# Half of two gates' k-tiles as seven-product blocks in merge chunks 2 to 4

**Profile.** How to read it: one execution, slowest core, us unless ns; L and a number is a source line. 1 busy time by engine, 2 the same in 40 slices (tenths; PEclk the granted TensorE clock), 3 DMA queues, 4 the chain that set the end, 5 groups by cost and what they waited for, 6 DMA issues and landing times.

```text
span 1168.5 us, 14507 instructions
## 1 busy us (share of the span) xinstructions
PE 1160.8 (99%) x5307; PEld 966.2 (83%) x5307; DVE 731.7 (63%) x906; ACT 546.2 (47%) x670; POOL 43.8 (4%) x37
## 2 busy tenths in 40 slices
PE   8999999999999999999999999999999999999998
PEld 7788888888888888888888888888888888888887
DVE  6686578576576576567567555665556456555653
ACT  6565445445444544545535544435434443543432
POOL 1110000000010010000000000000000000000000
PEclk9999999999999999999999999999999999999999
DMA  9998789658568578587677696477549546755870
GB/s 336 322 274 292 260 283 332 212 182 297 186 210 308 193 251 290 182 269 255 203 260 229 246 287 206 156 229 262 183 158 300 181 165 218 256 208 200 282 242 36
DMA packets 147613, 275.85 MB, mean 236 GB/s; under 512 B 9389, under 2 KB 32613, under 8 KB 147568
## 3 DMA queue, kind: packets, MB, share of 16 engines
q1 hardware_dynamic: 135488, 258.31, 66.0%
q10 hardware_dynamic: 11600, 16.87, 4.6%
q0 software_dynamic: 480, 0.07, 0.0%
HBM read 251.34 MB, written 26.24 MB: 238 GB/s over the span
## 4 chain that ended last, share of the span: by engine, by line
PE 99%; DMA 0%; DVE 0%; issue 0%
PE acc L1362 32%; PE acc L1370 32%; PE acc L1366 32%; PE side L1401 1%; PE side L1393 0%; PE side L1417 0%; PE side L1426 0%; PE side L1428 0%; PE side L1424 0%; PE side L1402 0%; DMA cst<-in_consts_dram 0%; PE side L1449 0%; PE acc L1456 0%; PE acc L1341 0%; PE side L1476 0%; PE side L1478 0%
## 5 line engine op out<-in xcount | busy, mean ns | idle before, releaser
L871 DVE TENSOR_TENSOR w_lo<-w_raw,w_hi 128x1024 fp32r<-128x1024 f32 x407 | 495.9, 1222 | 373.0 <-ACT w_hi L551 372.1
L551 ACT ACTIVATE w_hi<-w_raw 128x1024 fp32r<-128x1024 f32 x407 | 429.8, 1060 | 539.6 <-PE acc L1370 527.2
L1362 PE MATMUL acc<-w_hi,hT_hi 128*128 128x512 f32 x1148 | 308.3, 390 | 0.0
L1366 PE MATMUL acc<-w_lo,hT_hi 128*128 128x512 f32 x1148 | 306.9, 389 | 0.0
L1370 PE MATMUL acc<-w_hi,hT_lo 128*128 128x512 f32 x1148 | 306.9, 389 | 0.0
L1366 PEld LDWEIGHTS acc<-w_lo,hT_hi 128*128 128x128 f32 x1148 | 215.5, 188 | 45.0
L1370 PEld LDWEIGHTS acc<-w_hi,hT_lo 128*128 128x128 f32 x1148 | 215.5, 188 | 44.8
L1362 PEld LDWEIGHTS acc<-w_hi,hT_hi 128*128 128x128 f32 x1148 | 214.2, 188 | 44.3 <-issue 0.9
L1362 PE MATMUL acc<-w_hi,mT_hi 128*128 128x512 f32 x252 | 67.5, 389 | 0.0
L1366 PE MATMUL acc<-w_lo,mT_hi 128*128 128x512 f32 x252 | 67.4, 389 | 0.0
L1370 PE MATMUL acc<-w_hi,mT_lo 128*128 128x512 f32 x252 | 67.3, 389 | 0.0
(11 more groups left out here) (191 smaller groups left out, 586.2 us busy)
## 6 DMA issues: line engine op xcount, KB each, us to landing
w_raw<-in_w_in_dram SPq DMA_DIRECT2D x142, 1024.0 KB, 6.3
w_raw<-in_w_mem_kv_dram SPq DMA_DIRECT2D x16, 1024.0 KB, 6.0
w_raw<-in_w_out_dram SPq DMA_DIRECT2D x16, 1024.0 KB, 5.3
w_raw<-in_w_proj_a_dram SPq DMA_DIRECT2D x12, 1024.0 KB, 5.0
w_raw<-in_w_proj_m_dram SPq DMA_DIRECT2D x8, 1024.0 KB, 5.0
w_raw<-in_w_proj_b_dram SPq DMA_DIRECT2D x8, 1024.0 KB, 5.0
turned_oz<-group SPq DMA_DIRECT2D x44, 128.0 KB, 4.7
group<-turned_oz SPq DMA_DIRECT2D x11, 512.0 KB, 4.2
```

The lines of the kernel that those rows point to most:

```text
L551: act.activation(whi[:, s % RING], raw[:, slot, UK * (s % 2):UK * (s % 2) + UK], ACT.Copy)\
L871: dve.tensor_tensor(wlo[:, s % RING], raw[:, (s // 2) % RING, UK * (s % 2):UK * (s % 2) + UK], whi[:, s % RING].bitcast(F32), ALU.subtract ...
L1362: pe.matmul(banks[t][:], x_pair[0][:, k + j, toks[t]], whi[:, s % RING, j], start=first and j == 0, stop=False)
L1366: pe.matmul(banks[t][:], x_pair[0][:, k + j, toks[t]], wlo[:, s % RING, j], start=False, stop=False)
```

**Starting point.**

| What | Value |
|---|---|
| median time, 3 runs | 1170.31 us |
| span of the profiled execution | 1168.5 us |
| TensorE busy | 1160.8 us (99%) |
| VectorE busy | 731.7 us (63%) |
| ScalarE busy | 546.2 us (47%) |
| TensorE's granted clock | 9 in each of the 40 slices |
| chain that ended last | TensorE 99% |

**Computes.**

```python
h = _rmsnorm(x, norm_g[l])
proj = h @ w_in[l]
qa, ka, va, za, qb, kb, vb, zb, fb, qm, zm, gl = _split_cols(proj, IN_WIDTHS)
...
ua = (oa * jax.nn.silu(za)) @ w_proj_a[l]
ub = (ob * jax.nn.silu(zb)) @ w_proj_b[l]
um = (om * jax.nn.silu(zm)) @ w_proj_m[l]

g = jax.nn.sigmoid(gl.reshape(B, S, N_BRANCH, D_MODEL) + b_gate[l])
merged = g[:, :, 0] * ua + g[:, :, 1] * ub + g[:, :, 2] * um
x = x + (merged @ w_out[l]).astype(x.dtype)
```

**Modification.** In merge chunks 2 to 4 (`n` of 1 to 3), two of the three gates are computed together. For k-tiles 0 to 7 they go through four blocks, each of two k-tiles, two token tiles and two gates: seven products of three matmuls stand in for eight. Sums of token tiles are made once, during merge chunk 1, and sums of weight tiles are made by VectorE in every block. The block's products have four units (`q` of 0 to 3) with 1, 2, 2 and 2 products. For k-tiles 8 to 15 the two gates have eight ordinary units, which stand between the blocks. A chunk so has 46 units instead of 38, with the same loads in bytes. After the last block VectorE folds the products into the two gates (`fold_products`). `mix_last` now stands after the `lo` of units 3 and 4, and TensorE calls `chunk_free(c + 1)` at unit 3. The turn and the split of the merged rows move to later units. The first merge chunk and the rest of the kernel keep their units.

```diff
-L_MERGEDT = 6
+L_MERGEDT = 10
...
-U_MERGEDT = 4
-U_MERGED_SPLIT = (13, 14)
+U_MERGEDT = 24
+U_MERGED_SPLIT = (34, 35)
+U_MIX = (3, 4)
+U_TOKEN_SUMS = (22, 28)
+U_FOLD = (21, 22, 23, 25, 26, 27, 28)
...
+S_BLOCKS = 4
+PAIR_C = 8
+PAIR_UNITS = []
+PAIR_LOADS = []
+for kind, at, run in (("s", 0, 4), ("c", 0, 2), ("s", 1, 4), ("c", 0, 2), ("s", 2, 4), ("c", 1, 1), ("s", 3, 4),
+                      ("c", 1, 3)):
+    for q in range(run):
+        if kind == "s":
+            if q == 0:
+                PAIR_LOADS.append(("s", 0, 2 * at))
+            PAIR_UNITS.append(("s", at, q, len(PAIR_LOADS) - 1))
+        else:
+            k = PAIR_C + UK * sum(u[0] == "c" and u[1] == at for u in PAIR_UNITS)
+            if k % LK == 0:
+                PAIR_LOADS.append(("c", at, k))
+            PAIR_UNITS.append(("c", at, k, PAIR_LOADS.index(("c", at, k // LK * LK))))
+PAIR_LEN = len(PAIR_UNITS)
+PAIR_S_END = max(i for i, u in enumerate(PAIR_UNITS) if u[0] == "s") + 1
+PAIR_U = PAIR_LEN + CU + sum(PROJ_K) // UK
+LOADS = MERGE_U // 2
...
+PAIR_END = [max(s for s in range(PAIR_U) if pair_load(s) == i) for i in range(LOADS)]
...
+    token_sums = [m[:, 8:16].rearrange("p (h b j) s -> p h b j s", h=2, b=4)
+                  .rearrange("p h b j (i s) -> p h b (j i) s", i=2) for m in mT]
+    fold = [part(0, 512), part(512, 512)]
...
+
+    p1, p3, p5, p7 = side
...
+                        kind, gate, k = PAIR_LOADS[i]
+                        if kind == "c":
+                            load(gate_pair[:, :, gate, CW:], c, k, slot)
+                        else:
+                            sp.dma_start(raw[:, slot, 0::2], gate_pair[:, k:k + 2, 0, CW:][:, :, bass.ds(c, CW)])\
+                                .then_inc(load_in[slot], 16)
+                            sp.dma_start(raw[:, slot, 1::2], gate_pair[:, k:k + 2, 1, CW:][:, :, bass.ds(c, CW)])\
+                                .then_inc(pair_in[slot // 2], 16)
...
+            def hi_pair(u0, n, s, lc):
+
+                ld = pair_load(s)
+                slot = ld % RING
+                act.wait_ge(load_in[slot], 16 * lc[slot] + 16 * (ld // RING + 1))
+                if s >= RING:
+                    act.wait_ge(unit_used, u0 + s - RING + 1)
+                else:
+                    act.wait_ge(unit_used, u0 + last_use(s, PAIR_U) - PAIR_U + 1)
+                if s < PAIR_LEN and PAIR_UNITS[s][0] == "s":
+                    kind, j, q, ld = PAIR_UNITS[s]
+                    act.wait_ge(pair_in[slot // 2], 32 * (n - 1) + 16 * (j // 2) + 16)
+                    if q == 0:
+                        act.activation(whi[:, s % RING, 0], raw[:, slot, 0], ACT.Copy).then_inc(hi_done, 1)
+                        return
+                    if q == 2:
+                        act.wait_ge(t13_done, S_BLOCKS * (n - 1) + j + 1)
+                    if q == 3:
+                        act.wait_ge(t4_done, S_BLOCKS * (n - 1) + j + 1)
+                    first = 0 if q == 2 else 2
+                else:
+                    first = UK * (s % 2) if s >= PAIR_LEN else PAIR_UNITS[s][2] % LK
+                act.activation(whi[:, s % RING], raw[:, slot, first:first + UK], ACT.Copy).then_inc(hi_done, 1)
+
+            def merge(n):
+                lc = [base[s] + n * merge_l[s] for s in range(RING)]
+                u0 = merge_start(m0, n)
...
             def mix_last(n, t, c):
 
-                dve.wait_ge(unit_used, m0 + n * MERGE_U + MERGE_U)
+                dve.wait_ge(unit_used, merge_start(m0, n + 1))
                 dve.wait_ge(gate_tanh, 6 * n + 6)
...
+            def sum_tokens(h):
+
+                dve.wait_ge(scores_done, 2 * GROUPS)
+                if h:
+                    dve.wait_ge(ts_lo, h)
+                a = part(0, 1024).rearrange("p (b k s) -> p b k s", b=4, k=2)
+                for t in range(TT):
+                    hi, lo_ = (x[:, 4 * h:4 * h + 4, t * P:(t + 1) * P].rearrange("p (k b) s -> p b k s", b=2)
+                               for x in hT)
+                    dve.tensor_tensor(a[:, 2 * t:2 * t + 2], hi.bitcast(F32), lo_.bitcast(F32), ALU.add)\
+                        .then_inc(token_sum, 1)
+                a11, a12, a21, a22 = (part(256 * b, 256) for b in range(4))
+                dve.wait_ge(token_sum, 6 * h + 2)
+                dve.tensor_tensor(a22, a21, a22, ALU.add).then_inc(token_sum, 1)
+                dve.tensor_tensor(a21, a11, a21, ALU.subtract).then_inc(token_sum, 1)
+                dve.wait_ge(token_sum, 6 * h + 4)
+                dve.tensor_tensor(a11, a22, a11, ALU.subtract).then_inc(token_sum, 1)
+                dve.wait_ge(token_sum, 6 * h + 5)
+                dve.tensor_tensor(a12, a12, a11, ALU.subtract).then_inc(token_sum, 1)
+
+            def token_sums_lo(h):
+                dve.wait_ge(ts_hi, h + 1)
+                hi, lo_ = (x[:, h].rearrange("p b k s -> p (b k s)") for x in token_sums)
+                dve.tensor_tensor(lo_, part(0, 1024), hi.bitcast(F32), ALU.subtract).then_inc(ts_lo, 1)
...
+            def lo_pair(u0, n, s):
+
+                ld = pair_load(s)
+                r = raw[:, ld % RING]
+                if s < PAIR_LEN and PAIR_UNITS[s][0] == "s":
+                    kind, j, q, ld = PAIR_UNITS[s]
+                    if q == 0:
+                        dve.wait_ge(hi_done, u0 + s + 1)
+                        dve.tensor_tensor(wlo[:, s % RING, 0], r[:, 0], whi[:, s % RING, 0].bitcast(F32), ALU.subtract)\
+                            .then_inc(lo_done, 1)
+                        return
+                    if q == 2:
+
+                        done = S_BLOCKS * (n - 1) + j + 1
+                        dve.wait_ge(lo_done, u0 + s)
+                        dve.tensor_tensor(r[:, 0:2], r[:, 1::2], r[:, 0:2], ALU.subtract).then_inc(t13_done, 1)
+                        dve.wait_ge(t13_done, done)
+                        dve.tensor_tensor(r[:, 3], r[:, 3], r[:, 0], ALU.subtract).then_inc(t2_done, 1)
+                        dve.wait_ge(t2_done, done)
+                        dve.tensor_tensor(r[:, 2], r[:, 2], r[:, 3], ALU.subtract).then_inc(t4_done, 1)
...
+            def fold_products(u0, n, s):
+
+                f0 = 8 * (n - 1)
+                if s == U_FOLD[0]:
+                    dve.wait_ge(unit_used, u0 + PAIR_S_END)
+                    dve.wait_ge(p1_copied, n)
+                    gate_in(n, 1, 0, p1, folded)
+                    dve.tensor_tensor(fold[0], p6[:], fold[0], ALU.add).then_inc(folded, 1)
+                if s == U_FOLD[1]:
+                    dve.wait_ge(folded, f0 + 2)
+                    dve.tensor_tensor(fold[1], p7[:], fold[0], ALU.add).then_inc(folded, 1)
+                    dve.wait_ge(folded, f0 + 3)
+                    dve.scalar_tensor_tensor(gates[1][:, 1], fold[1], rsx[:, 1:2], gate_b[:, 1], ALU.mult, ALU.add)\
+                        .then_inc(folded, 1)
+                if s == U_FOLD[2]:
+                    for t, bank in enumerate((p2, p4)):
+                        dve.wait_ge(folded, f0 + (4 if t else 1))
+                        dve.scalar_tensor_tensor(gates[1][:, t], bank[:], rsx[:, t:t + 1], gates[1][:, t],
+                                                 ALU.mult, ALU.add).then_inc(chunk_taken, 1)
+                if s == U_FOLD[3]:
+                    dve.tensor_tensor(fold[0], p5[:], fold[0], ALU.add).then_inc(folded, 1)
+                    dve.wait_ge(folded, f0 + 5)
+                    dve.scalar_tensor_tensor(gates[2][:, 0], fold[0], rsx[:, 0:1], gate_b[:, 2], ALU.mult, ALU.add)\
+                        .then_inc(folded, 1)
+                if s == U_FOLD[4]:
+                    dve.tensor_tensor(fold[1], p5[:], fold[1], ALU.add).then_inc(folded, 1)
+                    dve.wait_ge(folded, f0 + 7)
+                    dve.scalar_tensor_tensor(gates[2][:, 1], fold[1], rsx[:, 1:2], gate_b[:, 2], ALU.mult, ALU.add)\
+                        .then_inc(folded, 1)
+                for t, bank in enumerate((p3, c22)):
+                    if s == U_FOLD[5 + t]:
+                        dve.wait_ge(unit_used, u0 + PAIR_LEN)
+                        dve.wait_ge(folded, f0 + (8 if t else 6))
+                        dve.scalar_tensor_tensor(gates[2][:, t], bank[:], rsx[:, t:t + 1], gates[2][:, t],
+                                                 ALU.mult, ALU.add).then_inc(chunk_taken, 1)
+
...
+            def merge(n):
+                u0, c = merge_start(m0, n), c0 + 6 * n
+                for s in range(PAIR_U):
+                    lo_pair(u0, n, s)
+                    if s in U_MIX:
+                        mix_last(n - 1, U_MIX.index(s), c - 1)
+                    if s == U_MERGEDT:
+                        turn_merged(n - 1, oz_squares)
+                    if s in U_MERGED_SPLIT:
+                        merged_split(n - 1, U_MERGED_SPLIT.index(s))
...
+            def block_unit(u0, s, j, q):
+
+                slot = s % RING
+                b2, b4, b3, b1 = ([x[:, j // 2, b, j % 2] for x in token_sums] for b in range(4))
```

(219 more changed lines are left out.)

56 lines of the change are left out of this document (23 added, 33 removed).

**Predicted.** The prediction took TensorE to bound the merge chunks. It summed 1170.3 - 8.2 (saved matmuls) + 23 (idle at three heads) + 2 (later blocks) = 1187 us, range 1178 to 1198.

**Effect.** Run time went up by 1.8%.

| | Kernel before | Changed kernel |
|---|---|---|
| median time | 1170.76 us (4 runs) | 1191.42 us (4 runs, 1191.12 to 1191.79) |
| ratio, 95% interval | | 1.0176 [1.0162, 1.0191] |
| span of the profiled execution | 1168.5 us | 1189.8 us |
| mean granted clock of TensorE | 1.000 | 0.993 |

The change made the kernel slower by 20.7 us (1.8%). The first fence is from the page of the changed kernel: busy time by engine, then TensorE's and its clock's line over the span in 40 slices of 29.7 us, then the shares by engine of the chain that ended last.

The account below looks back on a forecast made before the run.

Parts of the forecast that it names:

- the main cause: Heads of merge chunks 2 to 4: unit 3 starts about 11 us after the head, about 7.7 us idle, three times 23 us.
- The saving: Merge chunks: three matmuls dropped in each of 12 blocks, 36 x 0.227 = 8.2 us off the path.
- I add 1 us a chunk at most: Behind the heads: VectorE needs about 7 us a block, TensorE 4.8, but ordinary units between give back; 2 us in the sum.
- The second, the clock: Matmuls of the changed chunks: the forecast priced a matmul at 0.227 us and had no term for a lower clock.
- the stretch of 97 us: Merge chunks before the change: TensorE busy for all 97 us of a stretch as long as a chunk at full granted clock.
- The rival that would have made the kernel faster: Chunk heads: first block's weights ready early, mix not holding unit 3, only saved matmuls count: 1162 us; chance of faster 0.10.

**Why the prediction was right, and which terms of it were off.**

The forecast was 1187 us with a range of 1178 to 1198, and the changed kernel took 1191.42 us, 20.7 us more than before. The direction and the main cause were right; two smaller terms were off, one on each side, and partly cancelled.

- The main cause, forecast as such: at the head of each changed chunk only one unit of the ring can be ready, because the next slot is freed by the last matmul of the chunk before: in the first changed chunk ScalarE starts on the next unit 0.20 us after the head. An ordinary unit there hides the conversion of the next ones behind 2.72 us of matmuls; the block's first unit has three matmuls, 0.7 us, and its units 1 to 3 need high parts, low parts and sums of weights made one after another by ScalarE and VectorE, and then the last mix of the chunk before, which VectorE reaches behind all of them. The forecast had unit 3 start about 11 us after the head, and the trace has 10.84 at all three heads. With 3.40 us of matmuls in front of it that is 7.44 us lost a head (7.7 forecast), 22.3 us in all. With two ordinary units at the head and the same work, the kernel took 1175.7 us, 16 us less, and TensorE no longer waited for the mix itself; what stayed were waits of 4.4 us a chunk, mostly for low parts.
- The two parts of that wait: with only the mix's multiplications moved ahead, unit 3 started 7.78 us after the head and the kernel took 1179.46 us. As that move measures it, the mix is worth about 3 us a head, the chain of splits and sums about 4.4.
- The saving was right: 12 matmuls a chunk, 8.2 us in all. From unit 5 on, each chunk takes 93.24 to 93.26 us, which is its 411 matmuls at 0.2267 us.
- The first term that was off is the next one of the forecast, "I add 1 us a chunk at most" for the blocks further on, 2 us in its sum. They cost nothing measurable: no time is left over in those 93.25 us. The reason that the forecast gave holds: with two ordinary units between the first three blocks and one before the fourth, TensorE never waited there. With the blocks closer, one ordinary unit between each two and two at the head, the three later blocks of the first changed chunk lost 0.5 to 0.6 us each. The first one lost 2.6 us behind its two ordinary units, as VectorE does the last mix there. An estimate fits the smaller figure: VectorE needs about 7 us for a block and 1.2 for an ordinary unit, TensorE 4.8 and 2.7, so with one ordinary unit a block VectorE is 0.7 us behind, and with two it is not.
- The second, the clock, was missing. The forecast took every matmul at 0.227 us. In the changed kernel the granted clock falls to 0.50 at each head, and the first matmuls behind the wait run at half speed: 2.6, 1.8 and 1.6 us are lost behind the waits of the three heads. With matmuls without use put into the idle places, the clock stayed at 1.00, unit 3 started as late as before, and the kernel took 1186.13 us, 5.3 us less: the price of the low clock.
- Some of the nearness of 1187 to 1191.42 is luck: the 2 us for the later blocks and 0.7 us too much for the heads stood against the missing clock. Two slips had no weight: the stretch of 97 us that the forecast read as a chunk's length is shorter than a chunk of the kernel before (103.36 us), and the parts that it names up to unit 3's start add up to 10.7 us, which it rounded up to 11.

The Trainium skill, page "TensorE: Matmul & The Clock Gate", section "HAM oscillation — how this bites in real kernels", says that TensorE's clock goes back to the low rate when its wait between bursts of matmuls is long enough, so that the next burst starts slow and the price is paid again in each round of a loop. The trace agrees that it is paid again at each head: the clock falls at all three, 0.50 in the windows from 778 to 784 us at the first. A long wait was not needed in every case: with the mix's multiplications moved ahead no wait was over 1.2 us, and the clock fell at two of the three heads.

The rival that would have made the kernel faster was a first block whose weights stand ready and a mix that does not hold unit 3. No run had both. With the mix out of the way but the weights not ready, the kernel was still 8.5 us slower than before.

**What to carry to other kernels.**

A cheaper product is only cheaper where its operands are ready: fewer matmuls in a unit also hide less of the conversion behind them, and more conversion is needed. Before placing such a unit, look at how many units of the ring can be prepared at that point and what else the preparing engine still owes there; ahead of a run of short units, put long ones. Here that brought back 16 of the 20.7 us, and not the gain: the preparing engine must also keep up with the short units that follow. When a new wait appears on an engine that was busy throughout, price the matmuls behind it too, at the clock that the trace grants there.

**What the runs showed of the hardware.**

The granted clock fell without a long idle place. In the kernel whose last mix had its multiplications moved ahead, TensorE's waits at each head were four, of 1.2 us at the longest, and still the clock was at half rate behind two of the three heads. Its waits in merge chunks 2 to 4 (total, times, longest), and windows at the first two heads and around the third (start, end and length, then busy time of PE, PEld, DVE, ACT and POOL, granted clock, DMA share and GB/s):

```profile
PE side L1807 <- ACT w_hi L929: 3.5, 3, 1.2
PE acc L1810 <- DVE w_lo L1485: 2.5, 3, 0.8
PE side L1810 <- DVE w_lo L1485: 2.3, 3, 0.8
PE acc L1807 <- ACT w_hi L929: 1.4, 3, 0.5
```

```profile
774.00:775.00 1.00, 0.64 (x3) 0.55 (x4) 0.93 (x2) 1.00 (x2) 0.00 (x0) 1.00 0.00 0
775.00:776.00 1.00, 1.00 (x5) 0.82 (x4) 1.00 (x2) 1.00 (x2) 0.00 (x0) 0.72 0.02 8
776.00:777.00 1.00, 1.00 (x3) 0.78 (x3) 1.00 (x2) 0.77 (x2) 0.00 (x0) 0.50 0.37 35
...
779.00:780.00 1.00, 1.00 (x6) 0.79 (x6) 1.00 (x3) 0.21 (x1) 0.00 (x0) 1.00 1.04 404
...
881.00:885.00 4.00, 3.92 (x10) 3.12 (x11) 3.93 (x6) 2.59 (x4) 0.00 (x0) 0.57 0.33 70
...
970.00:1010.00 40.00, 36.77 (x158) 29.00 (x157) 32.52 (x36) 18.10 (x20) 0.00 (x0) 1.00 0.62 195
```

At the first head the clock fell between 775 and 776 us, when the last of the waits, over at 774.36, was past. It did not fall at the third head, with the same instructions and the same waits. The chunks show it in their length: 106.72 and 106.68 us where it fell, 105.25 us where it did not. So at heads with the same instructions and waits the price of the clock can differ, and what decides between them was not found out.
